# Value projections of the gating MLP inside the attention loop, norms in twelve turns, and score matmuls of two banks ahead of their masks

**Profile.** One profiled execution on the slowest core, in us unless ns is written; L12 is line 12 of the kernel. 1 busy time (PEld: TensorE's weight loads), 2 busy tenths in 40 slices (PEclk: granted clock), 3 DMA queues, 4 the chain that ended last, 5 costly groups with the idle time before them and its releaser, 6 DMA issues.

```text
span 3628.6 us, 60111 instructions; the slowest of 8 cores (3610.6 to 3628.6 us)
## 1 busy us (share of the span) xinstructions
PE 3202.1 (88%) x22372; PEld 1933.6 (53%) x22372; DVE 1817.2 (50%) x4175; ACT 813.2 (22%) x1847; POOL 148.9 (4%) x285
## 2 busy tenths in 40 slices
PE   0388889995999999999997678899789999999995
PEld 0144444553666666666664334455456666666663
DVE  0355553226455555555555564532545555555556
ACT  0434320104111111111112353211331111111114
POOL 0000000000000000000000000000000000000000
PEclk9676879988999999999999778799899999999997
DMA  9944537843856556666654101133333433443422
GB/s 188 179 69 65 84 59 112 144 77 62 140 103 119 106 103 118 117 114 110 115 101 76 28 13 29 36 70 72 66 71 72 81 71 70 76 88 71 80 51 94
DMA packets 58699, 317.11 MB, mean 87 GB/s; under 512 B 5384, under 2 KB 22056, under 8 KB 23600
## 3 DMA queue, kind: packets, MB, share of 16 engines
q0 software_dynamic: 40208, 286.64, 44.4%
q1 hardware_dynamic: 18208, 26.61, 2.5%
HBM read 589.36 MB, written 12.57 MB: 166 GB/s over the span
## 4 chain that ended last, share of the span: by engine, by line
PE 79%; DVE 9%; issue 3%; another core or an unknown queue 3%; ACT 3%; DMA 2%; DVEq 0%; ACTq 0%; POOL 0%; POOLq 0%; SPq 0%
PE P L1435 18%; PE P L1422 18%; PE P L1402 18%; PE P L1059 6%; PE P L1193 4%; PE P L1151 3%; DVE tn L349 2%; PE P L527 2%; PE P L253 2%; DVE st L924 2%; PE P L559 2%; DMA ring<-w_all 1%; DVE Pr L949 1%; PE P L614 1%
## 5 line engine op out<-in xcount | busy, mean ns | idle before, releaser
L1027 DVE SCALAR_TENSOR_TENSOR xT<-P,modT,xT 128x343 f32<-128x343 f32 (+5 forms) x1248 | 740.6, 595 | 591.5 <-PE P L1402 427.5
L1422 PE MATMUL P<-hT,ring 128*128 128x345 bf16 (+3 forms) x3072 | 510.1, 320 | 20.9 <-ACT hT L385 20.9
L1435 PE MATMUL P<-hT,ring 128*128 128x343 bf16 (+3 forms) x3072 | 503.3, 318 | 0.0
L1402 PE MATMUL P<-gT,ring 128*128 128x343 bf16 (+4 forms) x2688 | 474.6, 322 | 26.1 <-DVE sacc L1031 16.3
L1466 ACT ACTIVATE c<-P,table_s 128x343 f32<-128x343 f32 (+4 forms) x264 | 172.4, 654 | 1227.7 <-PE P L1422 1227.7
L1422 PEld LDWEIGHTS P<-hT,ring 128*128 128x128 bf16 x3072 | 299.5, 98 | 195.9 <-issue 23.7
L1435 PEld LDWEIGHTS P<-hT,ring 128*128 128x128 bf16 x3072 | 299.8, 98 | 174.7
L1402 PEld LDWEIGHTS P<-gT,ring 128*128 128x128 bf16 x2688 | 263.7, 98 | 189.6 <-issue 32.5
L1519 DVE TENSOR_TENSOR gT<-c,P 128x343 bf16<-128x343 f32 (+4 forms) x264 | 141.2, 535 | 386.5 <-PE P L1435 354.2
L1402 PE MATMUL P<-gT,far 128*128 128x343 bf16 (+4 forms) x1536 | 265.9, 315 | 0.0
L232 POOL DMA_DIRECT2D ring<-w_all x216 | 114.3, 531 | 2796.0 <-PE P L1435 828.1
(11 more groups left out here) (180 smaller groups left out, 3019.4 us busy)
## 6 DMA issues: line engine op xcount, KB each, us to landing
ring<-w_all POOLq DMA_DIRECT2D x216, 1024.0 KB, 10.5
far<-w_all POOLq DMA_DIRECT2D x56, 1024.0 KB, 12.6
xT<-x SPq DMA_DIRECT2D x2, 3096.0 KB, 81.9
y<-xT SPq DMA_DIRECT2D x8, 686.0 KB, 4.2
xT<-x SPq DMA_DIRECT2D x1, 3088.0 KB, 65.9
y<-xT SPq DMA_DIRECT2D x4, 684.0 KB, 3.9
x<-x SPq DMA_DIRECT2D x1, 1024.0 KB, 64.8
wraw<-wsT SPq DMA_DIRECT2D x2, 512.0 KB, 4.5
```

What stands on the lines that cost most here:

```text
L1027: ins = dve.scalar_tensor_tensor(out=xT[:, m, xc(a):xc(a) + p], in0=bank[b][:, 0:p], scalar=modT[:, l, gate + m, 0:1], in1=xT[:, m, xc(a): ...
L1402: ins = pe.matmul(bank[b][:, 0:z - a], v[:, k, (m % 8) * 128:(m % 8 + 1) * 128], gT[g % 2][:, k, fw(a):fw(z)], start=(k == 0), stop=(k == 3))
L1422: ins = pe.matmul(bank[b][:, 0:z - a + 2], v[:, k, :], hT[:, k, hc(a) - 2:hc(z)], start=(k == 0), stop=(k == NCH - 1))
L1435: ins = pe.matmul(bank[b][:, 0:z - a], v[:, 16 + k, :], hT[:, k, hc(a):hc(z)], start=(k == 0), stop=(k == NCH - 1))
```

**Old kernel.**

| what | before |
|---|---|
| time, median of 3 | 3623.92 us |
| the profiled execution's own time / its span | 3629.68 us / 3628.6 us |
| TensorE busy (weight loads beside it) | 3202.1 us, 88% (1933.6 us) |
| VectorE, ScalarE, GpSimd busy | 1817.2, 813.2, 148.9 us |
| granted clock of TensorE, mean over each core | 0.918 to 0.924 |
| value projections (L1193), busy, both layers | 151.5 us |
| DMA: moved / read from HBM | 317.11 MB / 589.36 MB |

**Reference program.**

```python
def block(x, c, ...):                      # two layers of this, then a final rms_norm
    sh1, sc1, gt1, sh2, sc2, gt2 = split(silu(c) @ w_ada + b_ada, 6)
    h = rms_norm(x, g1) * (1 + sc1) + sh1
    q, k, v, gu, gv = split(h @ w_in)      # 1024 | 256 | 256 | 1024 | 1024 columns
    attn = windowed attention(rope(q), rope(k), v, sinks)   # 128 previous keys and self
    gvn = rms_norm(gelu(gv), gm_gain)
    gm = gelu(gu) * (masked 128x128 W_s per channel group @ gvn + b)
    x = x + gt1 * (concat([attn, gm]) @ w_out)
    h2 = rms_norm(x, g2) * (1 + sc2) + sh2
    x = x + gt2 * ((silu(causal conv3(h2 @ w_gate)) * (h2 @ w_up)) @ w_down)   # d_ff 5632
```

**Patch.**

- The value projections (`pe_gv`), their Gelu and their sums of squares move from a stage of their own into the attention loop, one block per turn, in the turn of the probabilities. Their memory (and two more slab buffers, `away`) overlays 13 of the 16 chunks of x: those are fetched again from the input (layer 0) or from a copy in HBM that is stored at the end of layer 0 (layer 1).
- The out-projection of attention (oa) comes after the u projections and the spatial gate; the spatial matmuls run three channel groups behind u instead of one.
- A norm is spread over twelve turns of four chunks: the square of four chunks as soon as their additions are done, the mean one turn later (always in bank 7), the application of the tile before spread over the turns. ScalarE applies four of four chunks instead of three (not in the last tile).
- In the channel MLP the first two chunks run their tiles 0 and 1 before tile 2 of either; the down groups 9 and 10 are added up in PSUM at the end (eight matmuls per unit instead of twice four, with one addition into x).
- The prologue takes modulation slabs of scale and shift in turn, and norms a pair of channel chunks when its pair of slabs is done; x comes by chunks instead of by token tiles.
- Scores: both banks' score matmuls, alternating between the two 64-row halves, then both masks.
- In layer 1's first pass the first two query projections run inside the key stage. The modulation slabs of layer 0 beside the later stages are placed anew.

```diff
 def slab_list():
-    out = [("ada", 0, j) for j in list(range(8, 16)) + list(range(0, 8))]
+    out = [("ada", 0, j) for j in FIRST]          # FIRST = [j + k for j in range(8) for k in (8, 0)]
...
-            out += [("kv", l, p), ("q", l, p, 0), ("q", l, p, 1)]
+            out += [("kv", l, p), ("q", l, p, 0), ("q", l, p, 1), ("gv", l, p, 0), ("gv", l, p, 1)]
...
+    x_keep = nc.dram_tensor("x_keep", [128, NCH - AWAY, XW], F32, kind="Internal").ap()
+    ring += [place_away("away%d" % i, 8192 * i, [128, 4096], BF16) for i in range(FAR)]
...
+    def beside_act(nm, k, ready, step):           # turn k of 13
+        n, j = divmod(k, 4)
+        if k < 12:
+            norm_act_square(nm, n, j, ready)
+        if n and j == 0:
+            norm_act_root(nm, n - 1)
+        if n == 3:
+            for c4 in range(4):
+                step(2, c4)
+        elif n and j:
+            for c4 in ((0,), (1, 2), (3,))[j - 1]:
+                step(n - 1, c4)
+    def beside_pe(nm, k):
+        if k:
+            norm_pe_mean(nm, (k - 1) // 4, (k - 1) % 4)
...
     def pe_scores(p, n):
             for i in range(2):
-                for par in range(2):
-                    q = nxt()
+                two = (nxt(), nxt())
+                for par, q in enumerate(two):
                     at_bank["s", p, n, 2 * i + par] = q
                     pe.wait_ge(*at(*busy[q]))
-                    for jj in range(2):
+                for jj in range(2):
+                    for par, q in enumerate(two):
                         pe.matmul(bank[q][:, jj * 256:jj * 256 + 256], qT[64 * par:64 * par + 64, 2 * i + jj, :],
                                   KT[64 * par:64 * par + 64, i, k0:k0 + 256], start=(jj == 0), stop=False)
+                for q in two:
                     ins = pe.matmul(bank[q][:, :].rearrange("p (j n) -> p j n", j=2), ident, ...)
...
     attention, pe_side():
                     if 0 <= t - 4 < nq:
                         pe_values(p, t - 4)
+                    if 0 <= t - 3 < NG:
+                        pe_gv(p, t - 3)
                     if 0 <= t - 3 < nq:
                         pe_ptr(p, t - 3)
     attention, act_side():
                     if 0 <= t - 4 < nq:
                         act_o(p, t - 4)
+                    if 0 <= t - 3 < NG:
+                        act_gelu(p, t - 3)
                     if 0 <= t - 3 < nq:
                         act_pT(p, t - 3)
...
     gated_mlp, pe_side():
-            for ps in range(2):
-                for n, b in enumerate(groups):
...
-            for h in range(9):
-                if h < 8:
-                    pe_u(h)
...
-                if h:
-                    pe_spatial(h - 1)
...
+            for t in range(8 + AHEAD):            # AHEAD = 3
+                if t < 8:
+                    pe_u(t)
+                if t >= AHEAD:
+                    pe_spatial(t - AHEAD)
+            pe_out(l, "oa", lambda k, a, z: actA[:, k, a:z], order_a, tiles, beside_a)
+            pe_out(l, "og", lambda k, a, z: A[k][:, a:z], order_g, tiles, lambda n: beside_pe(nm2, n))
+            beside_pe(nm2, 12)
     gated_mlp, sp_side():
+            for m, end, done_by in ((AWAY, rows, None), (rows, NCH, ("sg_mm", (l, 7, 2)))):
+                src = x_keep[:, m - AWAY:end - AWAY, xc(o0):XW] if l else x_d[:, m:end, :]
+                sp.dma_start(out=xT[:, m:end, xc(o0):XW] if l else xT[:, m:end, :], in_=src)...
...
     channel_mlp, pe_side():
-            for ti in range(3):
-                for m in range(16):
-                    pe_down(10, m, ti)
-                if ti:
-                    norm_pe(nm_next, ti - 1)
-            norm_pe(nm_next, 2)
+            for k in range(12):
+                for m in range(4 * (k % 4), 4 * (k % 4) + 4):
+                    pe_last(m, k // 4)            # groups 9 and 10 into one bank
+                beside_pe(nm_next, k)
+            beside_pe(nm_next, 12)
```

More of the change, by code:

```diff
@@ L79, in slab_list @@
                 out += [("ada", 1, j) for j in ada_beside(fc)]
-        out += [("dn", l, 10, 0), ("dn", l, 10, 1)]
+        out += [("dn", l, g, half) for half in range(2) for g in (9, 10)]
     return out
@@ L301, in norm_act_stats, with norm_pe_mean @@
             act.wait_ge(*at(name, key))
[L302 to L309, removed]
-        a, b = TILES[nm][n]
-        q = nxt()
[L312 to L320, removed]
+        old = prior(nm, n, 2 - c4)
+        if old:
+            act.wait_ge(*at("nrm_mm", old))
+        act.activation(out=sq[c4 % 2][:, :, 0:b - a], in_=x_cols(nm, n, c4), func=AF.Square).then_inc(
+            *up("nrm_sq", (nm, n, c4)))
+    def norm_pe_mean(nm, n, c4):
+        a, b = TILES[nm][n]
+        if c4 == 0:
+            at_bank["nrm", nm, n] = 7
+            pe.wait_ge(*at(*busy[7]))
+        pe.wait_ge(*at("nrm_sq", (nm, n, c4)))
+        for j in range(4):
+            ins = pe.matmul(bank[7][:, 0:b - a], mean, sq[c4 % 2][:, j, 0:b - a], start=(c4 == 0 and j == 0),
+                            stop=(c4 == 3 and j == 3))
+        ins.then_inc(*up("nrm_mm", (nm, n, c4)))
+        busy[7] = ("nrm_sqrt", (nm, n))
     def norm_act_root(nm, n):
@@ L339, in norm_dve_apply @@
         p = w - SG if last else w
[L340 to L346, removed]
+        if c4 == 0:
+            dve.wait_ge(*at("nrm_rs", (nm, n)))
+            dve.wait_ge(*at(*h_free))
+        old = prior(nm, n, 2 - c4)
+        if old:
+            dve.wait_ge(*at("h_act", old))
+            if TILES[old[0]][old[1]][1] == PC + SG:
@@ L352, in norm_dve_apply @@
+        if last:
             dve.wait_ge(*at("nrm_t", (nm, n, c4)))
-            if n == 0 and c4 == 0:
-                dve.wait_ge(*at("gain5", (l, pi)))
             ch = 4 * c4 + 3
[L356 to L364, removed]
@@ L373, in norm_act_apply, with norm_act_step @@
+    def norm_act_step(nm, n, c4, h_free):
         l, pi = nm
         a, b = TILES[nm][n]
-        p = b - a - SG if b == PC + SG else b - a
+        last = b == PC + SG
+        p = b - a - SG if last else b - a
         sh = 0 if pi == 0 else 48
-        if n == 0:
+        if c4 == 0:
             act.wait_ge(*at("gain5", (l, pi)))
[L379 to L387, removed]
+            act.wait_ge(*at(*h_free))
+        act.wait_ge(*at("nrm_t", (nm, n, c4)))
+        for j in range(3 if last else 4):
+            ch = 4 * c4 + j
+            ins = act.activation(out=hT[:, ch, hc(a):hc(a) + p], in_=tn[c4 % 2][:, j, 0:p], func=AF.Identity,
+                                 bias=modT[:, l, sh + ch, 0:1], scale=A5[:, 2 * l + pi, ch, 0:1])
+        ins.then_inc(*up("h_act", (nm, n, c4)))
@@ new lines, in beside_pe, with beside_dve @@
+    def beside_pe(nm, k):
[13 more added lines that the diff above has]
+                step(n - 1, c4)
+    def beside_dve(nm, k, step):
+        n, j = divmod(k, 4)
+        if n == 3:
+            norm_dve_root(nm, 2)
+            for c4 in range(4):
+                step(2, c4)
+        elif n and j:
+            if j == 1:
+                norm_dve_root(nm, n - 1)
+            for c4 in ((0,), (1, 2), (3,))[j - 1]:
+                step(n - 1, c4)
+        elif n == 2 and nm[1] == 1:
+            norm_dve_flag(nm)
@@ new lines, in act_square, with pe_mean @@
+        def act_square(i):
+            c4, n = turns[i]
+            a, b = TILES[nm][n]
+            if n == 0:
+                act.wait_ge(*at("x_in%d" % c4))
+            if i >= 2:
+                act.wait_ge(*at("nrm_mm", (nm, turns[i - 2][1], turns[i - 2][0])))
+            act.activation(out=sq[i % 2][:, :, 0:b - a], in_=x_cols(nm, n, c4), func=AF.Square).then_inc(
+                *up("nrm_sq", (nm, n, c4)))
+        def pe_mean(i):
+            c4, n = turns[i]
+            a, b = TILES[nm][n]
+            q = 4 + n
+            pe.wait_ge(*at("nrm_sq", (nm, n, c4)))
+            for j in range(4):
+                ins = pe.matmul(bank[q][:, 0:b - a], mean, sq[i % 2][:, j, 0:b - a], start=(c4 == 0 and j == 0),
+                                stop=(c4 == 3 and j == 3))
+            ins.then_inc(*up("nrm_mm", (nm, n, c4)))
+            at_bank["nrm", nm, n] = q
+            busy[q] = ("nrm_sqrt", (nm, n))
@@ new lines, in act_pair @@
+        def act_pair(k):
+            ch = 2 * k
+            act.wait_ge(*at("gain2", k))
+            for n in range(nt):
+                a, b = TILES[nm][n]
+                p = b - a - SG if b == PC + SG else b - a
+                i = nt * k + n
+                act.wait_ge(*at("nrm_t", (nm, n, k)))
+                act.activation(out=hT[:, ch, hc(a):hc(a) + p], in_=tn[i % 2][:, 0, 0:p], func=AF.Identity,
+                               bias=modT[:, 0, ch, 0:1], scale=A5[:, 0, ch, 0:1]).then_inc(*up("h_act", mark(i)))
@@ L414, in pe_side @@
             pe.wait_ge(*at("tableb_in"))
-            for k, (_, _, j) in enumerate(first):
+            around[0] = 4
+            for k, j in enumerate(FIRST):
                 pe_ada(0, j)
-                if k in (3, 6, 9, 12):
```

(141 more changed lines are left out.)

551 lines of the change are left out of this document (274 added, 277 removed).

**Predicted.** The prediction took TensorE to set the time, busy 3202.1 of 3628.6 us. From 3624 us it took 140 (norms), 20 (prologue) and 105 (attention) and added 15 (x fetched again), about 3374; prediction 3375 us, range 3305 to 3465.

**Outcome.** The edit saved 6.6% of the run time.

The changed kernel takes 3386.03 us (median of three), 0.934 of the kernel before [0.932, 0.937]: 238 us less; 3375 us was forecast. The profiled execution took 3385.63 us, its span 3384.4 us, the mean granted clock 0.948 to 0.953 (0.918 to 0.924 before). Some executions, one of the three of the changed kernel among them, had one die at a lower clock; ratios leave those out, so runs are compared by their ratios to the kernel before, and 0.01 of ratio is 36 us.

A forecast was written before the change was run, and what follows sets the result against it.

The forecast's parts named there:

- Norms: At the norms' boundaries: squares, means and applications in twelve turns beside the projection take 140 us off TensorE's waits.
- the tail: Behind the last matmul in the profile: time that comes on top of the norm waits, given no size of its own.
- Attention: In the attention loop of both layers: value projections fill the waits of its turns, net 105 us off.
- 150 us of value matmuls off the path: Value projections, 151.5 us busy over both layers, fill waits for divided probabilities, so most of it leaves the path.
- 45 us given back by table loads: In some 36 attention turns: a Gelu between exponentials wants two table loads per turn, 1283 ns each, perhaps 45 us lost.
- a turn is paced by the softmax chain: In attention: maxima, exponentials, division and transposes, not TensorE, pace the turns; 72.9 us of waits for divided probabilities.
- 37 of 50 busy us: In attention windows: TensorE is busy 37 of 50 us, at a granted clock of 0.62 to 0.72.
- Prologue: Before attention: pairs of channels normed as their modulation arrives take 20 us more off; most of its DMA time stays.
- Cost: At the out-projection: rows of x fetched again, in layer 1 first stored, add 15 us of waiting.

**Why the prediction was right.**

The main cause: the time fell by 238 us because TensorE stands idle less, and runs less at the lower clock, around two chains of other engines: the norms (additions on VectorE, squares on ScalarE) and the softmax of attention. Spreading the norms over twelve turns brought 100 us (with whole tiles put back alone, the kernel took 3487.7 us), moving the value projections into the attention loop 83 us (ratio 0.957 with them put back alone), and the paired scores about 12 us (0.938, an interval that overlaps the changed kernel's). With all three undone the ratio is 0.988, 195 us above the changed kernel's 0.934, so they add up to within the 10 us to which a ratio is known.

- **Norms, forecast 140 us, from 150.4 us of waits for squares, 20.9 us for new activations and the tail.** The four stretches that end in a norm became 131.0 us shorter. The step that these waits can go was right: at the four norms those for squares fell from 74.4 to 18.2 us, and the 20.9 us vanished. The size was read from the wrong sum: the forecast knew that a part of the 150.4 us stands in the prologue, which has its own term, but it is half, 76.1 us, so squares and activations give 77 us. The tail behind the last matmul didn't shrink (16.9 us before, 20.1 after). What made up for it wasn't in the forecast: TensorE's waits for VectorE's additions into x (28.9 us before, none after), and 24 us by which the same matmuls took less time at a higher clock (0.86 to 0.96 and 0.84 to 1.00 in the two stretches behind the out-projection). That the sum came out near 140 is luck. Of the 131 us the twelve turns by themselves carry 95; the remaining 36 lie in the two channel MLPs and go with the other edits there (two tiles of the first chunks ahead of the third, the last two down groups joined), which weren't run apart.
- **Attention, forecast 105 us net: 150 us of value matmuls off the path, 45 us given back by table loads.** Attention with values is 117.2 us shorter over both layers; 14 us of this are eight modulation slabs that moved from beside the values to the out-projection, which leaves 103 us. The move of the values alone is worth 83 us, so the forecast was met with the help of some 20 us from elsewhere: the paired scores, about 7 us here, and what no run took apart. The claim that a turn is paced by the softmax chain was right: without the values inside, TensorE waits 100.3 us for the divided probabilities, with them 2.4 us (and 35.8 us for a PSUM bank that the exponentials still read). That the values fill these waits is half of the account: with them inside TensorE is idle 38 us less, and its matmuls take 43 us less at a clock of 0.92 instead of 0.81 and 0.79. The forecast read the low clock but put no price on it, and it took its 37 of 50 busy us from the emptiest windows; over layer 0's attention TensorE was busy 272.5 of 321.3 us. The price of the table loads was about right, though 45 us was half of the loads' time with no reason given for the half: with a copy in place of the Gelu the kernel was 36 us quicker. A reading made after the result, that the loads lie beside TensorE's work and cost at most 16 us, was wrong. Most of their cost lies in the last turns of a pass, where TensorE has room; in the full turns, where it looks busy 47.75 of 50 us, they still cost 0.4 to 0.7 us a turn.
- **Prologue, forecast 20 us: 32.9 us.** By the two traces, norming pairs of channels as their modulation lands took away the first key projection's wait for the norm (17.3 us before) and the 13.0 us behind it until the next tile's keys were rotated, which the forecast didn't count. No run undid this edit alone.
- **Cost, forecast 15 us for x that is fetched again: the mis-sized term, and put on the wrong thing.** The attention half of the out-projection became 49.4 us longer in layer 0 and 0.9 us shorter in layer 1. Rows of x are fetched again in both layers, and in layer 1 that cost nothing that shows. What layer 0 has alone is modulation, which the forecast left out: twelve slabs were moved into that stage, and with four buffers they left no room to fetch weights ahead. The 49.4 us are 33.2 us of waits for weights, 10.3 us of the slabs' own matmuls, and 6 us by which the stage's other matmuls took longer (clock 0.80, before 0.95). About 18 us of this only changed place, since these slabs cost that much beside the values and u before, so the net cost is about 31 us. Spreading the slabs evenly made the two stages 10 us shorter, and the time moved by 10 us or less: what a better placing would give stays open.

The sum came within 11 us because errors cancel: 131 us for the norms, 103 for attention, 33 for the prologue and 8 for the u stages, which weren't forecast, less 31 of cost, are the 244 us between the two profiled spans.

**What to carry to other kernels.**

A stage paced by a chain of small operations is the place for dense, independent matmuls: 78 us of them cost 39 us in the first layer, and over both layers about half of the gain was waits that they fill (38 us), half the higher clock (43 us). A norm behind a projection should follow the projection's own order, so that only its last piece is left at the end; 100 us came from the order alone. Before a wait is put into a sum, look where it stands: half of the 150.4 us of waits for squares lay in the prologue, not at the norms. When work is moved between stages, count what each stage's buffers must hold: with twelve slabs more in one stage TensorE waited 33.2 us there for weights.

**What the runs showed of the hardware that was not expected.**

- Score matmuls that alternate between the two 64-row halves of TensorE run side by side even in a run of only four: these take 0.39 us, as long as two in a row on one half.
- A table load of ScalarE isn't started ahead: it begins when the data of the function that needs it have come (406.50, right behind the value matmuls), although ScalarE had been idle for 1.02 us just before. Taking 74 loads of 1283 ns away (95 us) made the kernel 36 us quicker, about 0.5 us for each.
- Parts of a change that raise the granted clock can still add up. Over the core the clock is 0.95 as changed, 0.93 without the values inside, 0.94 with norms by whole tiles and 0.92 with these and the scores undone at once; the times are 195 us together and one by one, to within some 10 us.
